# Plain block products in the first pair of the feed-forward layers and of the second projection

**Profiler page.** The page is one execution under the profiler, slowest core; times in us unless marked ns, Lnnn a source line. Parts: engine busy times, 40 slices in busy tenths (PEclk is TensorE's granted clock), DMA queues, the critical chain, the costliest instruction groups (busy, mean ns, idle before and its releaser), DMA issues. The chain is left out here.

```text
span 3681.5 us, 69547 instructions
## 1 busy us (share of the span) xinstructions
PE 3492.0 (95%) x29505; PEld 3282.6 (89%) x29505; DVE 2152.3 (58%) x3107; ACT 1150.9 (31%) x1973; POOL 1583.6 (43%) x1261
## 2 busy tenths in 40 slices
PE   8999987998989899999999899989979999999998
PEld 6999976777669899999999799987769899999998
DVE  6443656764984755555544845547766755555446
ACT  3000115663640333333200444435541433332100
POOL 4222222220012377777433378840033677776331
PEclk9999998999999999999999999999989999999999
DMA  7454540103331122222322133333351122223322
GB/s 234 160 187 154 182 138 25 33 24 81 80 101 43 32 72 72 70 69 71 123 89 73 62 126 120 124 122 100 100 158 55 54 72 72 69 69 117 96 88 75
DMA packets 396908, 349.04 MB, mean 95 GB/s; under 512 B 20275, under 2 KB 363857, under 8 KB 391486
## 3 DMA queue, kind: packets, MB, share of 16 engines
q1 hardware_dynamic: 391024, 323.93, 28.3%
q10 hardware_dynamic: 5454, 20.73, 1.4%
q0 software_dynamic: 128, 0.02, 0.2%
HBM read 254.68 MB, written 89.96 MB: 94 GB/s over the span
## 5 line engine op out<-in xcount | busy, mean ns | idle before, releaser
L1513 PE MATMUL ffn_acc<-ffn_BH,ffn_WH 128*128 128x384 f32 x1232 | 418.7, 340 | 23.5 <-DVE ffn_BL L1725 12.6
L1513 PE MATMUL ffn_acc<-ffn_BL,ffn_WH 128*128 128x384 f32 x1232 | 417.1, 339 | 0.0
L1513 PE MATMUL ffn_acc<-ffn_BH,ffn_WL 128*128 128x384 f32 x1232 | 416.7, 338 | 0.0
L1448 POOL TENSOR_TENSOR ffn_WL<-raw,ffn_WH 128x512 fp32r<-128x512 f32 x176 | 282.8, 1608 | 260.9 <-ACT ffn_WH L1599 260.9
L1942 PE MATMUL ffn_acc<-ffn_BH,ffn_WH 128*128 128x384 f32 x1056 | 354.4, 336 | 5.7 <-DVE ffn_BL L2006 4.3
L1942 PE MATMUL ffn_acc<-ffn_BL,ffn_WH 128*128 128x384 f32 x1056 | 354.2, 335 | 0.0
L675 PE MATMUL in_ab_acc<-hH,in_ab_wH 128*128 128x384 f32 (+2 forms) x840 | 288.0, 345 | 3.4 <-ACT hH L518 3.4
L1448 POOL TENSOR_TENSOR ffn_WL<-ffn_S,ffn_WH 128x512 fp32r<-128x512 f32 x176 | 274.5, 1570 | 33.8 <-ACT ffn_WH L1599 33.8
L675 PE MATMUL in_ab_acc<-hL,in_ab_wH 128*128 128x384 f32 (+2 forms) x840 | 282.7, 339 | 0.0
L1513 PEld LDWEIGHTS ffn_acc<-ffn_BH,ffn_WH 128*128 128x128 f32 x1232 | 234.2, 190 | 31.1 <-POOL ffn_WL L1448 14.6
L2015 DVE SCALAR_TENSOR_TENSOR xT<-ffn_acc,mod,xT 128x768 f32<-128x768 f32 x96 | 97.6, 1016 | 255.3 <-PE ffn_acc L1942 255.3
(11 more groups left out here) (686 smaller groups left out, 8739.4 us busy)
## 6 DMA issues: line engine op xcount, KB each, us to landing
spare<-in_ada_w SPq DMA_DIRECT2D x42, 1024.0 KB, 5.1
hidden<-ffn_up SPq DMA_DIRECT2D x44, 576.0 KB, 2.8
raw<-in_w_gate SPq DMA_DIRECT2D x44, 512.0 KB, 3.8
raw<-in_w_up SPq DMA_DIRECT2D x44, 512.0 KB, 3.8
raw<-in_w_down SPq DMA_DIRECT2D x80, 256.0 KB, 2.7
pT<-in_ab_out ACTq DMA_DIRECT2D x34, 576.0 KB, 3.4
raw<-in_w_in_ab SPq DMA_DIRECT2D x34, 512.0 KB, 4.9
raw<-in_w_in_c SPq DMA_DIRECT2D x32, 512.0 KB, 4.0
```

The costliest lines, as they stand in the source:

```text
L1448: self.nc.gpsimd.tensor_tensor(self.WL[:, slot], src, self.WH[:, slot].bitcast(F32), ALU.subtract).then_inc(lo, 1)
L1513: ins = self.nc.tensor.matmul(self.acc[:, bank, 0:n], w[:, slot, k, :], x(low, k), start=start and k == 0 and w is self.WH and low == 0, s ...
```

**Old kernel.**

| | us |
|---|---|
| median of 3 runs (3675.96 to 3680.68) | 3677.67 |
| profiled execution | 3683.28 |
| its span, first to last instruction | 3681.5 |
| TensorE busy in it | 3492.0 (95%) |
| VectorE | 2152.3 (58%) |
| GpSimd | 1583.6 (43%) |
| ScalarE | 1150.9 (31%) |

**Reference program.**

```python
def trunk(x, c, ...):
    for layer in range(DEPTH):
        mod = jax.nn.silu(c) @ ada_w[layer] + ada_b[layer]
        sh_m, sc_m, g_m, sh_f, sc_f, g_f = jnp.split(mod[:, None, :], 6, axis=-1)
        h = rms_norm(x, norm_mix_w[layer]) * (1.0 + sc_m) + sh_m
        if layer % 2 == 0:
            ...
        else:
            oc, hgrn_new = hgrn2_mixer(h @ w_in_c[j], st_hgrn[:, j], lb_all[j], norm_c_w[j], chunk_c)
            mix = oc.astype(x.dtype) @ w_out_c[j]
        x = x + g_m * mix
        h = rms_norm(x, norm_ffn_w[layer]) * (1.0 + sc_f) + sh_f
        x = x + g_f * ((jax.nn.silu(h @ w_gate[layer]) * (h @ w_up[layer])) @ w_down[layer])
```

**Change tried.** The first pair's seven products become eight plain ones, the blocks B12 and B22 are cast directly, and the token differences, which the second pair needs, are made behind the token sums in one room. Weight sums and differences are left out for the first pair. The outputs are taken bank by bank, multiplied by `rstd` (`take_block`, new). In `pe_group` the second pair waits for the differences.

```diff
 B11, B21, T1, T2, B22, T3, T4 = range(7)
+B12 = T3
...
-        self.diffs = [r.rearrange("p (k c) -> p k c", c=CH) for r in (room, room2)]
+        self.diffs = room2.rearrange("p (k c) -> p k c", c=CH)
...
     def pool_first(self, pool):
...
         low(pool, 3, self.A12, self.a12_hi, 1, self.a12_lo)
-        self.sums(pool, 0)
+        pool.wait_ge(self.raw2_in, 16)
+        low(pool, 1, self.A21, self.a21_hi, 1, self.a21_lo)
         low(pool, 0, self.A22, self.a22_hi, 1, self.a22_lo)
-        low(pool, 1, self.A21, self.a21_hi, 1, self.a21_lo)
-        low(pool, 2, S[:, 0], self.s1_hi, 1, self.s1_lo)
-        low(pool, 3, S[:, 1], self.s2_hi, 1, self.s2_lo)
-        self.differences(pool, 0)
-        low(pool, 2, S[:, 1], self.s4_hi, 1, self.s4_lo)
-        low(pool, 1, S[:, 0], self.s3_hi, 1, self.s3_lo)
...
     def pe_first(self, pe):
...
+        mixed(3, BX, B21, start=False, before=lambda k: pe.wait_ge(self.b_lo, HALF + k + 1)).then_inc(self.p1_mm, 1)
+        pe.wait_ge(self.a21_lo, 1)
+        mixed(1, BY, B11, stop=False).then_inc(self.p5_mm, 1)
+        pe.wait_ge(self.a22_lo, 1)
+        mixed(0, BY, B21, start=False).then_inc(self.p2_mm, 1)
+        self.token_sums(pe, 0)
+        self.token_sums(pe, 1)
+        mixed(2, BZ, B12, stop=False, before=lambda k: pe.wait_ge(self.b_lo, 2 * HALF + k + 1))
+        mixed(3, BZ, B22, start=False, before=lambda k: pe.wait_ge(self.b_lo, 3 * HALF + k + 1)).then_inc(self.p6_mm, 1)
+        self.token_sums(pe, 2)
+        mixed(1, BV, B12, stop=False).then_inc(self.p7_mm, 1)
+        mixed(0, BV, B22, start=False).then_inc(self.p4_mm, 1)
         pe.wait_ge(self.samples_ready, 1)
...
     def pe_group(self, pe, j):
...
+        if j == 1:
+            pe.wait_ge(self.t_lo, 2)
         mixed(0, BZ, T1).then_inc(self.p5_mm, 1)
...
     def act_first(self, act):
...
         act.wait_ge(self.ln_done, NCH)
         nc.scalar.activation(self.rstd[:, :], self.rstd[:, :], ACT.Exp, scale=-0.5).then_inc(self.rstd_done, 1)
+        weigh(0)
+        self.of_difference(act, T1, 0)
+        self.of_difference(act, T2, 1)
+        self.of_difference(act, T4, 2)
+        act.wait_ge(self.t_lo, 6)
+        weigh(1)
+        self.act_ahead(act, 1)
+        act.wait_ge(self.p7_mm, 1)
+        self.of_difference(act, T3, 3)
...
     def dve_first(self, dve):
...
         dve.wait_ge(self.diff_half, 1)
         self.minus_diff(diff, 0, 1)
-        self.low_direct(dve, B22, 1, 1, 2)
+        dve.wait_ge(self.rstd_done, 1)
+        self.take_block(dve, 0, 0, BX, self.p1_mm, self.u3_copied)
         self.low_of_difference(dve, T1, 0)
         dve.wait_ge(self.t_lo, 2)
         self.minus_diff(diff, 1, 1)
...
+        self.low_of_difference(dve, T4, 2)
+        self.take_far(dve, 0, 0)
         dve.wait_ge(self.diff_half, 2)
-        self.minus_diff(diff2, 1, 1)
-        self.low_of_difference(dve, T4, 2)
+        self.minus_diff(diff, 1, 1)
+        self.take_far(dve, 0, 1)
         self.low_of_difference(dve, T3, 3)
-        dve.wait_ge(self.rstd_done, 1)
+
+    def take_block(self, dve, u, c, bank, ready, taken):
+        at = slice(c * CH, (c + 1) * CH)
+        dve.wait_ge(ready, 1)
+        self.nc.vector.tensor_tensor(self.out[u][:, at], self.acc[:, bank, 0:CH], self.rstd[:, at], ALU.mult).then_inc(taken, 1)
```

More of the change, by code:

```diff
@@ L1475, in pool_first @@
     def pool_first(self, pool):
-        low, S = self.low, self.S
+        low = self.low
         pool.wait_ge(self.first_in, self.first)
@@ L1538, in pe_first @@
         pe.wait_ge(self.a11_lo, 1)
-        mixed(2, BX, B11, stop=False, before=lambda k: pe.wait_ge(self.b_lo, k + 1)).then_inc(self.p1_mm, 1)
+        mixed(2, BX, B11, stop=False, before=lambda k: pe.wait_ge(self.b_lo, k + 1)).then_inc(self.far1a_mm, 1)
         pe.wait_ge(self.a12_lo, 1)
-        mixed(3, BY, B21, before=lambda k: pe.wait_ge(self.b_lo, HALF + k + 1)).then_inc(self.p2_mm, 1)
+        mixed(3, BX, B21, start=False, before=lambda k: pe.wait_ge(self.b_lo, HALF + k + 1)).then_inc(self.p1_mm, 1)
@@ L1542, in pe_first @@
+        mixed(1, BV, B12, stop=False).then_inc(self.p7_mm, 1)
+        mixed(0, BV, B22, start=False).then_inc(self.p4_mm, 1)
         pe.wait_ge(self.samples_ready, 1)
-        far(2, BFAR1, 0, True, before=lambda k: pe.wait_ge(self.h_lo, k + 1)).then_inc(self.far1a_mm, 1)
+        far(2, BFAR1, 0, True, before=lambda k: pe.wait_ge(self.h_lo, k + 1)).then_inc(self.p3_mm, 1)
         far(3, BFAR1, 1, False, before=lambda k: pe.wait_ge(self.h_lo, HALF + k + 1)).then_inc(self.far1_mm, 1)
-        pe.wait_ge(self.a22_lo, 1)
@@ L1557, in pe_first @@
[L1557 to L1563, removed]
     def pe_group(self, pe, j):
@@ L1610, in of_difference @@
         for h in range(2):
-            self.nc.scalar.copy(self.BH[:, which, 2 * h:2 * h + 2, :], self.diffs[which == T3][:, 2 * h:2 * h + 2, :]
+            self.nc.scalar.copy(self.BH[:, which, 2 * h:2 * h + 2, :], self.diffs[:, 2 * h:2 * h + 2, :]
                                 ).then_inc(self.t_hi, 1)
@@ L1631, in far_high, with weigh @@
                 self.scaled(self.hH[:, k, 0:TP - 2 * CH], g.xT[:, k, 2 * CH:TP], k, self.h_hi)
-        def weigh(n, c):
+        def weigh(c):
             for k in range(HALF):
-                ins = nc.scalar.activation(self.diffs[n][:, k, :], g.xT[:, k, c * CH:(c + 1) * CH], ACT.Copy,
+                ins = nc.scalar.activation(self.diffs[:, k, :], g.xT[:, k, c * CH:(c + 1) * CH], ACT.Copy,
                                            scale=self.sc[:, k, 0:1])
@@ L1648, in act_first @@
         self.direct(B21, 1, 0)
-        self.samples_high(act)
-        far_high(0)
         act.wait_ge(self.raw2_in, 16)
+        high(1, self.A21, self.a21_hi)
         high(0, self.A22, self.a22_hi)
[L1653 to L1656, removed]
+        self.direct(B12, 0, 1)
         self.direct(B22, 1, 1)
@@ L1659, in act_first @@
             nc.scalar.activation(self.sq, g.xT[:, KD - 1, :], ACT.Square).then_inc(self.sq_done, 1)
[L1660 to L1666, removed]
+        self.samples_high(act)
+        far_high(0)
+        far_high(HALF)
         act.wait_ge(self.samples_ready, 1)
         log_sum(0)
[L1669 to L1676, removed]
-        log_sum(1)
[L1678 to L1682, removed]
+        log_sum(1)
         log_sum(2)
@@ L1732, in low_of_difference @@
             self.nc.vector.tensor_tensor(
-                self.BL[:, which, 2 * h:2 * h + 2, :], self.diffs[which == T3][:, 2 * h:2 * h + 2, :],
+                self.BL[:, which, 2 * h:2 * h + 2, :], self.diffs[:, 2 * h:2 * h + 2, :],
                 self.BH[:, which, 2 * h:2 * h + 2, :].bitcast(F32), ALU.subtract).then_inc(self.t_lo, 1)
@@ L1749, in dve_first @@
         self.low_direct(dve, B21, 1, 0, 1)
+        self.low_direct(dve, B12, 0, 1, 2)
+        self.low_direct(dve, B22, 1, 1, 3)
         dve.wait_ge(self.ms_step, 4)
@@ L1765, in dve_first @@
         self.minus_diff(diff, 1, 1)
-        self.add_c11(dve, 0)
+        self.take_block(dve, 1, 0, BY, self.p2_mm, self.c21_done)
+        self.take_block(dve, 0, 1, BZ, self.p6_mm, self.c22_done)
+        dve.wait_ge(self.u3_copied, 1)
+        dve.wait_ge(self.c22_done, 1)
+        dve.sem_inc(self.near1, 1)
         self.low_of_difference(dve, T2, 1)
```

45 lines of the change are left out of this document (21 added, 24 removed).

**After the run.** Change in run time: +0.21%.

Timed beside the kernel before, the changed kernel took 3687.58 us (median of 12 runs) against 3680.43 (12 runs), a ratio of 1.0021 with a 95% interval from 1.0012 to 1.0030: 7 us slower, with the whole interval above 1. The forecast was 3690, 12 us above the median known then. The profiled execution took 3689.55 us, its span 3687.8.

What follows compares the result with a forecast made beforehand. TensorE, busy for 95% of the span, was taken as the bound. Second pairs starting later (6.4 us) and taking longer (5.6) sum to 12.0 us over the 3677.67 median: 3690 us, range 3681 to 3697.

Steps and rivals of the forecast that it cites:

- The products: First pair of each phase: eight plain products for seven, 2.1 us more work; third sum ends at 19.8, products at 32.5.
- The chain: Behind the third sum: serial differences in one room, 22.9 us; second pair starts at 42.7 (projection 44.0), 6.4 us later.
- The second pair: Second pair of each phase takes 26.3 us at the lowered clock: longer by 1.5, 2.1 and 2.0, 5.6 us.
- The total: Whole kernel: 12.0 us slower, 3690 us, 0.33%; forecast of +7.4 to +16 us has chance 0.66.
- the second: Rival at each phase's start: clock rises early, first products at full speed; 2.2 us slower, 3680; chance 0.12.
- the third: Rival: clock rises later at the phases' start and after the idle stretch; 19.1 us slower, 3697; chance 0.18.
- The first: Rival ahead of the second pair: A11's cast need not wait for differences; 29.0 us off, 3648.7; chance 0.04.

Runs made afterwards that it cites:

- kept up: Changed kernel with 60 products more behind each first pair, into a bank nobody reads, so that TensorE's clock stays up: 3689.07 us, ratio 1.0033 to the kernel before.
- padded kernel: Kernel before with 12 increments of an unused semaphore more on each of four engines behind the first feed-forward layer's first pair: ratio 0.9994 to the kernel before.
- A11 early: Changed kernel with the second pair's A11 cast behind T1's cast and the far bank emptied earlier: 3694.01 us, ratio 1.0043 to the kernel before.
- two rooms: Changed kernel with T1, T2, T4 made in a room of their own and the first weighing earlier: 3654.94 us, ratio 0.9941 to the kernel before.
- earlier weights: Kernel with two rooms, plus casts of A12, S1, S2 and the first pair's activation ahead of T3's cast: 3648.47 us, ratio 0.9924 to the kernel before.

**Why the prediction was right.**

**The products.** Right: the third sum ended at 19.6 (19.8), the first pair at 32.4 (32.5). Two sizes were off and cancelled: the clock rose 4.5 to 5 us behind the first product instead of 6.5, and a few short waits for VectorE's low parts (0.16 and 0.46 in the first layer) were not in my sum.

**The chain.** Right in every link and in its order. (The list of ScalarE's order before ends too soon: the third Ln, Exp and A12's cast follow it, at 2100.64, 2102.53 and 2105.73.) It took 23.6 us in the first layer where I had 22.9: each round of the room some 5.0 instead of 4.8, partly, as I argue from the order on VectorE, since the output copies, which I had costed at nothing, stand ahead of T2's low parts, and 0.37 more for GpSimd's low part, which ran beside a difference. The second pairs were later by 1.66, 4.08 and 2.26, **8.0** instead of 6.4 us.

**The second pair.** It took 25.92, 25.28 and 26.13 us, not 26.3, mainly because the clock came back 5.7, 4.3 and 6.2 us behind its start. Longer by 1.1, 1.1 and 1.9, **4.0** instead of 5.6. The two terms' errors cancel: 12.0 forecast, 12.0 between the two profiles. That the sums match is luck. I had said that an earlier clock would save no more than 0.5; kept up, it saved 0.3 to 0.6 against one profile and nothing against the other.

**The base.** The first layer of the profile of before was not typical: the fall of the clock inside its first pair did not recur in two later profiles, whose third pair starts at 65.2 instead of 66.4. I read one profile's bad luck as part of the kernel (a fall as such came again in the profile of the padded kernel, with the third pair at 65.2); a typical loss of the phases is nearer 12.5 than 12.0.

**The total.** Of the 12.3 us forecast between medians 7.2 were measured, just under the +7.4 to +16 that I had given 0.66; by the ratio it is 0.21%. The step that was mis-sized is the silent one, that all else takes the same time: outside the three phases some 5 us were missing. The chance of 0.84 for slower by over 0.2% was high for an effect that came out at the edge of what can be told.

**The rivals.** The clock did not rise early enough for the second (4.6 us, it needed under 3.4) nor late enough for the third. The first named the wrong cure, as A11 early shows. That two rooms and earlier weights end at 3648.47, beside the 3648.7 it priced, is luck: their phases gain 24.6 us, not its 29.0, and the rest of the timed 28 is in the stretches that stay open. The range's lower end, 3681, is 1 us above the second rival's own sum, 3680.

**What to carry to other kernels.**

When work is moved off one operand's path, look for what stands behind it in the same queue and in the same buffer: here eight plain products made the first pair independent of the differences, and one shared room made the second pair wait for them instead. When A11's cast was moved, the wait that it ended came back at the next weight, 24 products later; giving the differences a buffer of their own removed it. So try the buffer before the order. And check the price of a slow clock against the engine that is nearly as late: here GpSimd took back what the clock gave.

**What the runs showed of the hardware.**

The same instructions took up to 6 us more or less from one execution to the next: from the first to the last group of TensorE's products the HGRN phase took 269.1, 270.2 and 264.1 us in three profiles of one kernel, the last two on different chips. A comparison by the profile has to be made phase by phase.

VectorE and GpSimd held each other up by whole instructions: of four equal instructions on VectorE beside one on GpSimd, one took 1.62 us and the two around it 0.60 and 0.61.
